# Both layers of a two-layer mixture-of-experts kernel close with the same steps: three experts' rows kept on chip, four fixed experts

## The edit

Four experts instead of three are fixed (units 0 to 3 are experts 0 to 3), and 12 instead of 13 are sorted. The load order changes: expert 3's gate and up weights come before expert 2's down weights, and are issued ahead of the wait for the router; expert 2's down weights come behind it. Units 13, 14 and 15 instead of 14 and 15 stay on chip: 13 and 14 side by side on the 128 partitions of one buffer, and unit 15 in four row groups of 32 partitions, with a selection matrix that repeats its 32 rows four times. The read-back of the token rows is issued right after the last weights in both layers; the spare units, which run only when an expert has more rows than its unit, come behind it. Both layers add in the transposed layout, where the products by the identity are now transposes that accumulate (`is_transpose=True`). Layer 1 gates in that layout, turns `x` back to tokens afterwards and takes the final norm from PSUM; the spread of `g2` over partitions goes away. The diff, cut to its core:

```diff
 SPARE = (2, 8)
-FIXED = 3
+FIXED = 4
...
 OUT_PIECES = 2
-GATE_ROW_PLACE, GAIN_ROW_PLACE = 13, 14
-END_BANK = (0, 4, 2)
-END_ORDER = (1, 0, 2)
-ROW_BANK = (0, 1, 7, 0, 1, 7)
-LAST_ROWS = MAIN + TAIL
-SUM_BANK = (0, 1, 3, 4, 5, 6, 0, 1)
-SUMMED = 2
+GAIN_ROW_PLACE = 14
+SUM_BANK = (0, 1, 3, 4, 5, 7, 6, 0)
+END_BANK = ((2, 4), (1, 5), (3, 7))
+SUMMED = 3
+PAIR = (E_ALL - 3, E_ALL - 2)
+SCATTERED = ((E_ALL - SUMMED + 1) // 2, (E_ALL - SUMMED) // 2)
 LAST = (E_ALL - 2, E_ALL - 1)
-RANK_AT = (5, 8, 11, 3, 4, 6, 7, 9, 10, 12, 13) + LAST
+RANK_AT = (5, 8, 11, 4, 6, 7, 9, 10, 12, 13) + LAST
 LEAST = LAST[1]
...
@@ -151,9 +150,8 @@
     def down(u):
         return [("d", u, half) for half in range(2)]
 
-    order = gate_up(0) + gate_up(1) + down(0) + gate_up(2) + down(1)
-    order += down(2) + gate_up(3)
-    for u in range(4, AHEAD):
+    order = gate_up(0)
+    for u in range(1, AHEAD):
         order += gate_up(u) + down(u - 1)
     return order + down(AHEAD - 1)
...
+                kept = 0 if u == LEAST else 1 if u in PAIR else None
+                if kept is not None:
+                    eng.wait_ge(y_out[kept], 16 * SCATTERED[kept] * (l + 1))
+                elif SCATTERED[u % 2] * l + u // 2:
+                    eng.wait_ge(y_out[u % 2], 16 * (SCATTERED[u % 2] * l + u // 2))
                 return
             if u > AHEAD:
                 eng.wait_ge(y_spare[l], 16 * (u - AHEAD))
 
         def y_of(q):
             l, u = divmod(q, UNITS_E)
-            if u in LAST:
-                return y_sb[0][MAIN * (u - LAST[0]):MAIN * (u - LAST[0]) + MAIN, :]
+            if u in PAIR:
+                return y_sb[1][MAIN * (u - PAIR[0]):MAIN * (u - PAIR[0]) + MAIN, :]
             return y_spare_sb if is_spare(u) else y_sb[u % 2]
...
@@ -647,7 +639,7 @@
                 if more:
                     gate_up_weights(l, 2, 2, 2, 4)
                     down_weights(l, 1, 1)
-                down_weights(l, 2, 2)
+                gate_up_weights(l, 3, 3)
                 sp.wait_ge(htok_ps, 2 * NT * (l + 1))
                 sp.wait_ge(ordered, l + 1)
                 if more:
@@ -658,9 +650,9 @@
                     return sp.value_load(order[0:1, at:at + 1], min_val=0, max_val=E_ALL - 1)
 
                 sp.wait_ge(xt_ps, unit_of(l, 0) + 1)
-                before = ranked(FIXED)
-                gate_up_weights(l, FIXED, before)
-                for u in range(FIXED + 1, AHEAD):
+                down_weights(l, 2, 2)
+                before = FIXED - 1
+                for u in range(FIXED, AHEAD):
                     e = ranked(u)
                     gate_up_weights(l, u, e)
                     down_weights(l, u - 1, before)
...
-                if l == DEPTH - 1:
-                    break
+                def token_rows(hi_in, lo_in):
+
+                    for t in range(NT):
+                        sp.dma_start(y_hi[:, t, :], y_rows.ap()[P * t:P * t + P, :]).then_inc(hi_in[t], 16)
+                        sp.dma_start(y_lo[:, t, :], y_rows.ap()[TOK + P * t:TOK + P * t + P, :]).then_inc(lo_in[t], 16)
+
+                for i in range(2):
+                    sp.wait_ge(y_out[i], 16 * SCATTERED[i] * (l + 1))
+                sp.wait_ge(slot_free, max(loads.last(l, p) for p in END_PLACES) + 1)
+                token_rows(y_hi_in, y_lo_in)
+                if not more:
+                    sp.wait_ge(slot_free, loads.last(l, GAIN_ROW_PLACE) + 1)
+                    sp.dma_start(gain_row, a["final_norm_g"].partition_broadcast(P)).then_inc(gain_row_in, 16)
                 sp.wait_ge(routed, l + 1)
-                overflow(sp, lambda o: [], spare_loads)
-                for i in range(2):
-                    sp.wait_ge(y_out[i], 16 * (E_ALL - SUMMED) // 2 * (l + 1))
-                sp.wait_ge(slot_free, max(loads.last(l, p) for p in END_PLACES) + 1)
-                for t in range(NT):
-                    sp.dma_start(y_hi[:, t, :], y_rows.ap()[P * t:P * t + P, :]).then_inc(y_hi_in[t], 16)
-                    sp.dma_start(y_lo[:, t, :], y_rows.ap()[TOK + P * t:TOK + P * t + P, :]).then_inc(y_lo_in[t], 16)
-
...
-            overflow_last(sp, spares_first, end_again)
+                overflow(sp, lambda o: [], spare_loads, lambda: token_rows([y_again] * NT, [y_again] * NT), [(y_again, 0, 32 * NT)])
+
+            for t in range(NT):
+                sp.wait_ge(y_ready, t + 1)
+                dst = outs[0][0, :, :] if t == 0 else outs[1][0, P * (t - 1):P * t, :]
+                sp.dma_start(dst, y_lo[:, t, :]).then_inc(stored_y, 16)
             sp.wait_ge(out_free, DEPTH + 1)
...
+            def least_rows(l):
+
+                pe.wait_ge(last_hot_ready, 2 * l + 2)
+                pe.wait_ge(last_ready, 2 * l + 1)
+                for t in range(NT):
+                    ins = nc.tensor.transpose(bank[7][:, P * t:P * t + P], least_hot[:, t, :, :].rearrange("p j n -> p (j n)"), ident)
+                ins.then_inc(last_ps, 1)
+
...
-            def gate_rows():
...
-            def x_early():
-
-                pe.wait_ge(row_ready, 6)
-                x_tokens(0)
-                x_tokens(1)
-
...
+            def pair_product(k, start=True, stop=False):
+
+                nc.tensor.matmul(bank[SUM_BANK[k]][:, 0:TOK], y_sb[1][:, P * k:P * k + P], last_sel, start=start, stop=stop)
+
+            def least_product(k):
+
+                r = slice(TAIL * (k // 2), TAIL * (k // 2) + TAIL)
+                nc.tensor.matmul(bank[SUM_BANK[k]][:, 0:TOK], y_least[r, P * (k % 2):P * (k % 2) + P], least_sel[r, :], start=False, stop=False)
+
+            def pair_products(l):
+
+                pe.wait_ge(y_act, unit_of(l, PAIR[1]) + 1)
+                pe.wait_ge(y_dve, unit_of(l, PAIR[1]) + 1)
+                for k in range(6):
+                    pair_product(k)
 
             used = {}
 
...
                     if u == 1:
                         last_rows(l)
                     if u == 2:
-                        pe.wait_ge(last_ready, l + 1)
+                        least_rows(l)
+                    if u == 3:
+                        pe.wait_ge(last_ready, 2 * l + 2)
                     if i:
                         hidden_T(unit_of(l, units[i - 1]), frees=True)
                     if u == 0 and l + 1 < DEPTH:
...
-                if units[-1] == LAST[1] and l + 1 < DEPTH:
+                if units[-1] == LEAST:
                     pe.wait_ge(routed, l + 1)
                     used[l] = pe.value_load(ctl[0:1, 0:1], min_val=0, max_val=1)
                 hidden_T(unit_of(l, units[-1]), frees=steady)
                 down(l, units[-1])
-                if ends:
-                    x_tokens(2)
-                    end_products(0)
+                if units[-1] == LEAST:
+                    pair_products(l)
                 settle(units[-1])
 
...
+            def combine(l, again):
+
+                if again:
+                    pair_products(l)
+                pe.wait_ge(y_act, unit_of(l, LEAST) + 1)
+                pe.wait_ge(y_dve, unit_of(l, LEAST) + 1)
+                pair_product(6)
+                for k in (0, 2, 4, 6, 1, 3, 5):
+                    least_product(k)
+                more = l + 1 < DEPTH
                 for k in range(KD):
                     if k % 4 == 0:
-                        pe.wait_ge(y_mixed, 2 * NT * l + NT * (k // 4 + 1))
-                    if k >= 6:
-                        pe.wait_ge(scat_done, 8 * l + k - 5)
-                        pair(k)
+                        pe.wait_ge(y_mixed, mixed_before(l, again) + NT * (k // 4 + 1))
+                    if k == KD - 1:
+                        pe.wait_ge(scat_done, 8 * l + 1)
+                        pair_product(k)
+                        least_product(k)
                     for t in range(NT):
                         ins = nc.tensor.matmul(bank[SUM_BANK[k]][:, P * t:P * t + P], y_hi[:, t, P * k:P * k + P], ident, start=False,
-                                               stop=t == NT - 1)
+                                               stop=t == NT - 1, is_transpose=True)
                     ins.then_inc(scat_ps, 1)
-                    if k >= 2:
+                    if more and k >= 2:
                         norm_sum(2 * l + 2, k - 2)
-                for k in range(KD - 2, KD):
-                    norm_sum(2 * l + 2, k)
-                norm_spread(2 * l + 2)
...
+                    return
+                for half in range(2):
+                    for k in range(4 * half, 4 * half + 4):
+                        pe.wait_ge(scat_done, 8 * l + max(k + 1, 3 * half + 3))
+                        for t in range(NT):
+                            ins = nc.tensor.transpose(bank[END_BANK[t][half]][:, P * (k % 4):P * (k % 4) + P], xT[:, k, P * t:P * t + P], ident)
+                    ins.then_inc(turned_ps, 1)
 
...
 
-                if l + 1 == DEPTH:
-                    pe.wait_ge(routed, l + 1)
-                    last_check()
-                    return
                 with pe.If(used[l] < 1):
```

(188 more changed lines are left out.)

165 lines of the change are left out of this document (37 added, 128 removed).

## The program it belongs to

```python
x = x + g1 * o                                   # after attention
h = _modulate(x, n2, sh2, sc2)                   # RMSNorm, scale and shift
# router: sigmoid, best group of 4 experts, best 2 in it, weights that sum to 1
hid = silu(einsum('nd,edf->nef', h, w_gate)) * einsum('nd,edf->nef', h, w_up)
out = einsum('nef,efd->nd', hid * gates[..., None], w_down)
x = x + g2 * out                                 # g2: one vector for context, one for latent tokens
...
y_prompt = _rms_norm(xc, final_norm_g)           # after the last layer
y_sample = _rms_norm(xs, final_norm_g)
```

## Where the time went without the edit

| | before |
|---|---|
| time, median of 3 runs | 1023.37 us (1022.71 to 1027.02) |
| the profiled execution: its time, its span | 1026.33 us, 1024.5 us |
| PE busy, share of the span | 940.8 us, 92% |
| DVE, ACT, POOL busy | 348.8, 252.8, 131.8 us |
| granted TensorE clock, mean | 0.985 |
| GB/s moved, slices 29 to 32 of 40 (717 to 820 us) | 423, 87, 278, 389 |
| GB/s moved, slices 33 to 40 (820 to 1024.5 us) | 385, 389, 397, 407, 413, 415, 397, 155 |
| loads of expert weights | 192 of 1,024 KB, median 27 to 29 us from issue to landing |

### Profiler output for the unedited kernel

How to read it: one execution, slowest core, us unless ns; L and a number is a source line. 1 busy time by engine, 2 the same in 40 slices (tenths; PEclk the granted TensorE clock), 3 DMA queues, 4 the chain that set the end, 5 groups by cost and what they waited for, 6 DMA issues and landing times.

```text
span 1024.5 us, 13521 instructions
## 1 busy us (share of the span) xinstructions
PE 940.8 (92%) x5209; PEld 460.4 (45%) x5209; DVE 348.8 (34%) x862; ACT 252.8 (25%) x604; POOL 131.8 (13%) x151
## 2 busy tenths in 40 slices
PE   4899989999999999987779998999999999988895
PEld 3345535555433444332354554565554344333342
DVE  2241167521752121111151005754157112121227
ACT  2220055421511111111151103554041111111124
POOL 4131000001111111110033100000121111110101
PEclk8999999999999999999989999999999999999999
DMA  9961376687999999999984026767927999999993
GB/s 345 395 233 36 145 275 247 247 351 305 376 371 391 395 392 393 399 413 413 384 298 151 20 83 225 296 243 289 423 87 278 389 385 389 397 407 413 415 397 155
DMA packets 58568, 313.64 MB, mean 306 GB/s; under 512 B 6826, under 2 KB 9094, under 8 KB 27520
## 3 DMA queue, kind: packets, MB, share of 16 engines
q1 hardware_dynamic: 50208, 288.54, 72.2%
q0 software_dynamic: 7424, 21.01, 5.9%
q10 hardware_dynamic: 864, 3.15, 0.8%
HBM read 300.01 MB, written 17.26 MB: 310 GB/s over the span
## 4 chain that ended last, share of the span: by engine, by line
PE 72%; DMA 19%; DVE 3%; SPq 2%; issue 2%; ACT 1%; POOL 1%; ACTq 0%; POOLq 0%; DVEq 0%
PE psum L1146 14%; DMA arena<-in_w_up 12%; PE psum L1571 8%; PE psum L1424 8%; PE psum L1212 7%; PE psum L1396 4%; PE psum L1387 4%; PE psum L1059 3%; PE psum L1542 3%; PE psum L1507 3%; DMA arena<-in_w_ada 3%; PE psum L1519 3%; PE psum L1158 2%; PE psum L1086 1%; DMA arena<-expert_rows 1%
## 5 line engine op out<-in xcount | busy, mean ns | idle before, releaser
L1146 PE MATMUL psum<-arena 128*64 128x512 f32 x480 | 217.3, 601 | 20.1 <-DMA arena<-in_w_up 20.0
L1149 PE MATMUL psum<-arena 128*64 128x512 f32 x480 | 217.7, 602 | 0.0
L1146 PEld LDWEIGHTS psum<-arena 128*64 128x64 f32 x480 | 64.6, 138 | 160.8 <-issue 157.8
L1212 PE MATMUL psum<-arena 128*64 128x512 f32 x480 | 110.9, 600 | 2.0 <-ACT arena L1741 0.9
L2210 DVE SCALAR_TENSOR_TENSOR arena<-arena,psum 64x512 f32<-64x512 f32 (+2 forms) x32 | 22.9, 714 | 247.8 <-ACT arena L1735 247.8
L1571 PE MATMUL psum<-arena 128*128 128x384 f32 x256 | 84.0, 488 | 0.6 <-PE psum L1571 0.6
L1424 PE MATMUL psum<-arena 128*128 128x384 f32 x256 | 83.4, 487 | 0.6 <-PE psum L1424 0.6
L1735 ACT ACTIVATE arena<-psum 64x512 f32<-64x512 f32 (+2 forms) x32 | 19.7, 617 | 254.3 <-PE psum L1149 233.0
L1149 PEld LDWEIGHTS psum<-arena 128*64 128x64 f32 x480 | 64.6, 138 | 0.0
L1424 PEld LDWEIGHTS psum<-arena 128*128 128x128 f32 x256 | 48.3, 190 | 34.6 <-issue 1.8
L1571 PEld LDWEIGHTS psum<-arena 128*128 128x128 f32 x256 | 48.2, 190 | 34.9 <-issue 2.5
(11 more groups left out here) (323 smaller groups left out, 1181.0 us busy)
## 6 DMA issues: line engine op xcount, KB each, us to landing
arena<-in_w_down SPq DMA_DIRECT2D x64, 1024.0 KB, 29.0
arena<-in_w_gate SPq DMA_DIRECT2D x64, 1024.0 KB, 27.4
arena<-in_w_up SPq DMA_DIRECT2D x64, 1024.0 KB, 27.7
arena<-in_w_ada SPq DMA_DIRECT2D x24, 2048.0 KB, 8.3
arena<-in_w_in SPq DMA_DIRECT2D x6, 2048.0 KB, 15.8
arena<-in_w_out SPq DMA_DIRECT2D x4, 2048.0 KB, 8.0
arena<-expert_rows SPq DMA_DIRECT2D x12, 512.0 KB, 10.9
arena<-in_w_in SPq DMA_DIRECT2D x2, 1664.0 KB, 14.1
```

The costliest lines, as they stand in the source:

```text
L1146: ins = nc.tensor.matmul(bank[b][0:MAIN, :], hg[:, k, 0:MAIN], row(wg[half], k), start=(k == 0), stop=(k == KD - 1))
L1149: ins = nc.tensor.matmul(bank[b][MAIN:P, :], hg[:, k, 0:MAIN], row(wu[half], k), start=(k == 0), stop=(k == KD - 1))
L1212: ins = nc.tensor.matmul(bank[6][MAIN * j:MAIN * j + MAIN, :], hidT[:, c, 0:MAIN], down_row(w[half], c)[:, 512 * j:512 * j + 512], start=( ...
```

## Timing with the edit

The edit hardly moved the run time (+0.40%).

The changed kernel takes 1028.31 us (median of 11 runs, 1025.31 to 1031.08), the kernel before 1023.37 beside it: a ratio of 1.0040, 95% interval 1.0026 to 1.0054. It is slower by 4.9 us in the medians. Its profiled execution has a span of 1028.0 us and a mean granted clock of 0.978; before it was 1024.5 us and 0.985.

A forecast was written before the change was run, and what follows sets the result against it. The prediction took the weight stream, about 413 GB/s, as the bound where the change acts. Its terms, 3 + 0.5 + 2 - 5.4, gave a gain of 0.1 us: no change, 1023 us, range 1014 to 1032.

The forecast's parts named there:

- Early loads: Layer 1, around the router's wait: expert 3's gate and up issued ahead of it, 2 MB, at most 5 us, counted as 3 us gained.
- One scatter less and an earlier read-back: Both layers' ends: one scatter of 64 rows less and the read-back issued earlier save about 1 us each, 2 in all.
- 0.5 us of early loads in layer 0: Layer 0, at the router's wait: the weight stream hardly paused there, so the earlier loads gain only 0.5 us.
- Layer 0's end unchanged: Layer 0, rows' landing to last update of x, 10.2 us: VectorE's eight updates and six mixes stay, so no gain.
- Layer 1's end 5.4 us longer: Layer 1, after the last rows: mixes, updates, turning, norm and scalings together 17.4 us instead of 12, 5.4 us lost.
- the forecast's 12 us: Layer 1's end in the kernel before: from the last rows at about 1007.3 us to 1019.3 us.
- slower rival: Early loads gain nothing; TensorE's products before the first update cost 1.5 us more in each end; about 1030 us; slower: 0.27.

## Review

### Why the prediction was wrong

The main cause: in both layers the change puts VectorE's copy of the last expert's output, and with it TensorE's products of the last three experts' rows (units 13 to 15), between the landing of the last token rows and the first update of x. In layer 0 TensorE has also been idle for 3.7 us by then and does them at a granted clock of 0.61. Moving the copy ahead of the mixes of the token rows, and nothing else, took the kernel from 1028.31 to 1024.24 us, 1.0008 of the kernel before (0.9991 to 1.0026); without the loss there is no measurable difference left. In the trace of that kernel layer 1 is still 4.4 us shorter up to the landing and its end 2.5 us longer.

- **Early loads: right.** The forecast was that two more megabytes ahead of the wait for the router, worth at most 5 us, would give 3 us in layer 1, because the stream of weights runs dry afterwards. The 3 us were chosen below that bound and not read from rows, and they came out close. With the old loads put back the changed kernel took 1031.92 us, 3.6 more, and the stretch from layer 1's start, behind its first projection, to the landing of its last rows grew by 3.1.
- **One scatter less and an earlier read-back, 1 us in each layer, and 0.5 us of early loads in layer 0: not shown.** Layer 1's stretch up to the landing fell by 3.9 us in all, which leaves 0.8 beside the 3.1 of the loads. In layer 0 the landing varied by 3.5 us between kernels of nearly the same code, more than the term.
- **Layer 0's end unchanged: the step that failed.** The forecast took VectorE's eight updates and six mixes for the path, let the gain of transposes in place of products and the cost of the branch for spare units cancel, and gave the copy and the products ahead of the first update no time at all. From the landing to the end of the next projection it took 37.4 us instead of 33.4. Of these 4.0 us, 3.1 lie before the first update: it came 5.84 us behind the landing instead of 2.77. The updates themselves did get faster, 5.3 us for all eight instead of 7.4, since TensorE fed a chunk of 128 features in 0.36 instead of 0.67 us; with plain products put back they took 7.1. So the last one ended 11.1 us behind the landing instead of 10.1 (the forecast read 10.2), only 1.0 later. But this gain was given back: POOL's four sums, 4.4 us, hang on the first updates and had been hidden behind the slow ones; now they ended 1.2 us behind the last, and all 24 norm sums came behind them and took 1.93 us, at the lower clock. That is 2.1 us, and 0.9 more lie between the norm sums and the end of the projection. The Trainium skill (Perfetto Trace Analysis, Optimizing Tensor Performance) says that a logical transpose should be run as a transpose and not as a standard matmul. The runs agree: with plain products in place of these transposes the kernel took 1031.72 us, 3.4 more.
- **What of it is order, what is clock.** Copying first gave 2.5 us back to the first update of layer 0. Keeping TensorE busy with added products while it waited, with the order left alone, gave 1.6 there and 0.9 in the norm sums, and took the kernel to 1024.66 us. Doing both did not add up (1025.42 us): the added products then came too late and lay on the path.
- **Layer 1's end 5.4 us longer: right in kind, too small.** From the scaling of the third pair of rows to the end of the last scaling of the norm, where the forecast's 12 us end, it went from 12.0 to 18.3 us, 6.3 more. Copying first took 2.0 of them away. The other 4.2 are the mechanism of the forecast as the trace shows it, with no run that isolates them: x is updated transposed, then turned back, squared in halves and scaled. To the end of the span it is only 4.3 more, because what follows the last scaling, the stores of the result, took 3.2 us instead of 5.2. The forecast has no term for these 2.0 us, and one trace of the kernel before can't say whether its 5.2 are usual.
- **The sum.** The forecast was -3 and -0.5 us for the loads, -2 for the scatter and the read-back, and +5.4 for layer 1's end. The traces have -0.9 for a landing in layer 0 that may be chance, -3.9 up to the landing in layer 1, +4.3 for layer 1's end, and +4.0 for layer 0's end, which was not in the sum. The forecast's slower rival named the right thing, products before the first update, but priced it at 1.5 us in each end and tied it to early loads that gain nothing.

What stays open is how often layer 1's end meets the half clock. In the changed kernel's trace the clock stood at 1.00 there; with the copy first in layer 0 alone it was 0.52 for 2.6 us and that end 1.6 us longer, and with the old loads it was 0.50 and that end 2.5 longer, all with the same code in it. The times of the kernel with the copy first in layer 0 alone run from 1022.88 to 1032.57 us, and its gain of 1.7 us in the median is within that spread; one trace of each can't say what share of this is the clock.

### What to carry to other kernels

When a transfer is what an end waits for, list by engine, in program order, what each engine does between the landing and the first result, and move everything there that does not need the transfer ahead of it: here one copy of 0.43 us held 2.5 us of products, or 3.7 at the lower clock. A faster step only pays as far as the next engine in the chain keeps up: eight updates that were 2.1 us faster ended in the wait for POOL's 4.4 us. And a signal that stands behind waits in its engine's program comes as late as those waits: with the copy moved ahead, TensorE's products still waited for a signal that ScalarE gives only behind its scalings of the token rows.

### What the runs showed of the hardware that was not expected

A wait of TensorE of about 3 us was followed by the lower of its two clock levels in some traces and by the full clock in others. In layer 1's end a wait of 2.72 us (changed kernel) and one of 2.89 us (plain products) were followed by a granted clock of 1.00; a wait of 3.16 us (copy first in layer 0 alone) by a fall to 0.52, and one of 3.66 us (old loads) by 0.50. But in layer 0's end of the kernel before a wait of 2.67 us, shorter than either of those that cost nothing, was followed by 0.51.

The clock also fell behind the transposes of layer 0: it read 0.76 between 527 and 532 us in the changed kernel, against 1.00 with products, and the 24 norm sums took 1.93 us in one block, against 0.86 for 18 and 0.42 for 6. The Trainium skill (TensorE: Matmul & The Clock Gate, Part 4: PE-mode transpose) says, beside figures for bf16, that transposes do not count as activity of TensorE in the way that products do. No run here shows that this is the reason. With transposes TensorE also waited 2.62 us ahead of the norm sums, with products 0.2 to 0.3 us; the changed kernel's trace read 0.95 while the transposes ran; and where products had been added ahead of the landing, the same transposes and the same wait of 2.62 us were followed by norm sums of 1.07 us.

Seven products of unit 15, with 32 rows each and in four row groups in turn, took 1.57 us at full clock, and one product of units 13 and 14, with 128 rows, 0.81.
